# Three edits to a streaming encoder step: the first residual's place, fp32 gate columns, and a block transpose on VectorE

## The chip, the cores and the metric

One core of one Trainium2 chip. The time is device microseconds of one launch; the kernel is run several times and the median counts. Lower is better.

## What is computed

One inference step of a two-layer encoder over 320 token rows (256 of a prompt, 64 of a sample), model width 1024. A layer adds half of a SwiGLU feed-forward to the residual stream, then a mixer, then half of a second feed-forward. The mixer multiplies the normed rows by one combined matrix `w_in` (3848 columns), whose columns serve three groups of heads: a gated DeltaNet, band attention, and retention. Their outputs go through `w_out`, and the result is added to the stream. Cut to what the change touches:

```python
h = rmsnorm(x, norm_mix)
u_qkv, z, b, a, ... = split(h @ w_in)          # b and a: 4 + 4 gate columns
beta, g = sigmoid(b), -exp(a_log) * softplus(a + dt_bias)
# DeltaNet, per chunk and head: decay = cumsum(g)
A = strict_lower((k * beta) @ k.T * exp(decay_i - decay_j))
sol = solve(I + A, [v * beta, k * beta * exp(decay)])   # unit lower triangle
v_new = sol_v - sol_k @ S
S = S * exp(decay_last) + (k * exp(decay_last - decay)).T @ v_new
x = x + concat(heads) @ w_out
```

## The kernel before

The stream is held transposed in `xT` (128 partitions, 8 column blocks, 320 tokens). All large products run as three fp32r matmuls: weights and rows are split into a high and a low part, and high x high, high x low, low x high are added up in PSUM. Weights stream through units of 2048 columns: SyncE loads a unit into one of three `raw` slots, ScalarE copies the high part into `whi` (L1127, in the mixer by halves L1136), VectorE subtracts for the low part `wlo` (L1516, L1529), and TensorE multiplies. `whi` and `wlo` have two slots, so the split of unit n waits until unit n-2 has been used; the semaphore `unit_used` counts units in order.

In the mixer the order of every engine is written out by hand in four lists: `PE_WORK`, `ACT_WORK`, `DVE_WORK`, `POOL_WORK`. A step is a word such as `part:3:0` (input unit 3, first quarter) or `Z:1:8`. Each engine goes through its list in order, and steps wait on semaphores for one another.

The input units come in the order of `IN_UNITS`; unit 2 is the `tail`, 128 columns from 2048 on, of which the first eight are the gate columns. Unit n writes PSUM banks 2 and 3 where n is even, 0 and 1 where it is odd, and its first part waits for `out:n-2`, VectorE's scaled copy out of PSUM (L1688; for the tail L1674). `ba` turns the eight gate rows to token rows.

The inverse of I + A works on 32x32 diagonal blocks, per tile of tokens (tiles 0 and 1 of 128 rows, tile 2 of 64) and for four heads at once, by levels of doubling size 2, 4, 8, 16 (then 32 and 64). It needs the running inverse in two orientations, `Wt` and `Wn`, which lie side by side in the buffer `Vn`. VectorE makes `Wt` (step `W`, L1747 and L1748); TensorE makes the first `Wn` from it by products with an identity (`T1`, L919) and ScalarE copies it (`t1`, L1355). At each level TensorE forms `Y` from U and `Wn` (L940), VectorE masks it (L1752), TensorE forms `Z` from `Y` and `Wt`, once for `Wt` (L962) and once, with operands exchanged, for `Wn` (L966), and VectorE subtracts both from the pair (L1761).

After the heads come four output units. The first two are woven into the lists (`proj:0:*`, `proj:1:*`, L859 to L861) among the last steps of the DeltaNet; `Su:2` is the last state product (L788) and `Suv:2` the state update on VectorE, four instructions (L1789). The third output unit (`third_products`, L710 to L712) uses buffers of its own for its split weights (`hx` on ScalarE, `lx` on VectorE, L1652). It writes the banks that `proj:0` used, so it waits for the first residual. The residual of unit d is the function `residual(d)` (L1897), which adds the PSUM banks to `xT`:

```python
                residual(0)
                split_lo(layer, U_OUT + 3)
                residual(1)
```

These lines stand behind the whole of `DVE_WORK`, whose last words are `lx Suv:2`.

Of the kernel before, what the change touches and what calls it, by code (L numbers as in the profile page):

```python
# [94 lines left out]
part:0:0 part:0:1 stat part:0:2 bkc part:0:3 part:1:0 part:1:1 part:1:2 part:1:3 part:2:0 part:2:1 part:3:0 ba  # L95
# [3 lines left out]
part:9:2 T1:2 T1:0 T1:1 Y:2:2 Y:0:2 oB:0 pT:1 part:9:3 sB:2 Z:0:2 Z:2:2 Y:1:2 ss:1 part:10:0 sA:2 Y:2:4 Y:0:4  # L99
# [12 lines left out]
tap:1 hi:9:1 lm:2 sq:0 btv:1 lm:0 ex:1 btv:2 rn:0 t1:2 t1:0 t1:1 oBv:0 hi:10:0 pTv:1 hi:10:1 tap:4 ed rn:1  # L112
# [16 lines left out]
Suv:2  # L129
# [21 lines left out]
PER_TILE = ("vt", "D", "G", "QK", "kt", "T1", "Y", "Z", "kS", "vn", "o", "Su", "on", "btok", "ctok", "cqk", "cqx", "oC", "R",  # L151
            "eD", "lm", "t1", "y", "as", "ktv", "vtv", "vnv", "osq", "Suv", "rno", "btv", "oCv", "ug",
# [3 lines left out]
def small_uses():  # L156

    yield ("stat", 0)
    for s in PE_WORK:
        if s == ("stat",):  # L160
            yield ("stat", 1)
        elif s[0] not in ("part", "proj"):
            yield s
    yield ("stat", 2)
# [9 lines left out]
def unit_cols(u):  # L174

    if u == U_IN + TAIL:
        return KD * P
    return DOWN_K * P if any(u0 + 2 * NJ <= u < u0 + U_FFN for u0 in (U_FFN1, U_FFN2)) else SLOT
# [50 lines left out]
def build(nc, x_prompt, x_sample, state_gdn, state_conv, cache_k, cache_v, state_ret, norm_ffn1, w_g1, w_u1, w_d1,  # L229
# [4 lines left out]
    with ctx:  # L234
# [30 lines left out]
        rs = sb("rs", [P, 3])  # L265

# [88 lines left out]
        baT = rsc[0:8, 0, :]  # L355
# [48 lines left out]
        def small(key):  # L404
            return psum[:, 4 + USE[key][0], :]
# [85 lines left out]
        @block.sync  # L491
        def _(sp):
            def load(layer, u, src):

                sp.wait_ge(lo_done, layer * UNITS + u + 1)
                n = src.shape[1] * src.shape[2]
                dst = raw[:, u % RAW, 0:n].rearrange("p (k c) -> p k c", k=src.shape[1])
                sp.dma_start(dst, src).then_inc(landed[u % RAW], 16)

            def view(w, layer, row0, rows, col, cols):  # L500
                return w[layer, row0:row0 + rows, col:col + cols].rearrange("(k p) c -> p k c", p=P)

            def ffn_units(layer, u0, wg, wu, wd):
                for j in range(NJ):
                    load(layer, u0 + 2 * j, view(wg, layer, 0, D_MODEL, j * 256, 256))
                    load(layer, u0 + 2 * j + 1, view(wu, layer, 0, D_MODEL, j * 256, 256))
                for b in range(KD):
                    for r in range(2):
                        load(layer, u0 + 2 * NJ + 2 * b + r, view(wd, layer, r * DOWN_K * P, DOWN_K * P, b * P, P))

            for t in range(2):
                sp.dma_start(tok[:, t, :], x_prompt[0, t * P:(t + 1) * P, :]).then_inc(x_loaded, 16)
            sp.dma_start(tok[0:DEC, 2, :], x_sample[0]).then_inc(x_loaded, 16)
            for layer in range(DEPTH):
                ffn_units(layer, U_FFN1, w_g1, w_u1, w_d1)
                for n, (kind, _, col) in enumerate(IN_UNITS):
                    load(layer, U_IN + n, view(w_in, layer, 0, D_MODEL, col, P if kind == "tail" else 256))
# [165 lines left out]
        def _(pe):  # L683
# [122 lines left out]
            for layer in range(DEPTH):  # L806
# [13 lines left out]
                for step in PE_WORK:  # L820
                    kind, t = step[0], (step[1] if len(step) > 1 else None)
                    if kind == "part":
                        part, s = step[2], (U_IN + t) % SPLIT
                        nb = 1 if t == TAIL else 2
                        parts = PARTS * nb // 2
                        ks = KD // parts
                        if part == 0 and t >= 2:
                            pe.wait_ge(*S("unit_out", RANK["out", t - 2]))
                        if t and (part == parts // 2 or t == TAIL):
# [51 lines left out]
                    if kind == "ba":  # L881
                        pe.wait_ge(*S("unit_out", RANK["out", TAIL]))
                        for n, (c0, _, L) in enumerate(TILES):
                            mm = turn(bank[0:L, 8 * n:8 * n + 8], baT[:, c0:c0 + L])
# [30 lines left out]
                    elif kind == "T1":  # L915
                        pe.wait_ge(*S("tri_done", RANK["W", t]))
                        for h in range(H):
                            for r in quarters(L):
                                mm = pe.matmul(bank[r, h * QB:(h + 1) * QB], Wt[r, h, :], C("block_ident")[r, :],  # L919
                                               start=True, stop=True)  # L920
                        fill(mm, step)
                    elif kind == "Y":
                        s = step[2]
                        if s == LEVELS[t][0]:
                            wait_drained(pe, ("T1", t))
                        else:
                            wait_drained(pe, ("Z", t, s // 2))
# [14 lines left out]
                    elif kind == "Z":  # L942
# [16 lines left out]
                        else:  # L959
                            for h in range(H):  # L960
                                for r in quarters(L):
                                    mm = pe.matmul(bank[r, h * QB:(h + 1) * QB], Y32[r, h, :], Wt[r, h, :],  # L962
                                                   start=True, stop=True)
                            for h in range(H):
                                for r in quarters(L):
                                    mm = pe.matmul(bank[r, (H + h) * QB:(H + h + 1) * QB], Wt[r, h, :], Y32[r, h, :],  # L966
                                                   start=True, stop=True)
# [147 lines left out]
        def _(act):  # L1115
# [140 lines left out]
            for layer in range(DEPTH):  # L1256
# [8 lines left out]
                for step in ACT_WORK:  # L1265
# [86 lines left out]
                    elif kind == "t1":  # L1352
                        key = ("T1", t)
                        wait_filled(act, key)
                        me.drain(A(Wn, compact(small(key)[0:L]), ACT.Copy), key)  # L1355
# [149 lines left out]
        def _(dve):  # L1505
# [14 lines left out]
            def split_lo_half(layer, u, c, me):  # L1520
# [8 lines left out]
                ins = V.tensor_tensor(wlo[:, s, cols], raw[:, u % RAW, cols], whi[:, s, cols].bitcast(F32), ALU.subtract)  # L1529
# [92 lines left out]
            for layer in range(DEPTH):  # L1622
# [7 lines left out]

                me.do(V.memset(up[:, :, 0:PAD], 0.0), "pads_zero")
# [3 lines left out]
                for step in DVE_WORK:  # L1635
# [8 lines left out]
                    if kind == "lo":  # L1644
                        split_lo_half(layer, U_IN + t, step[2], me)
                    elif kind == "lx":
# [12 lines left out]
                    elif kind == "out":  # L1659
# [13 lines left out]
                        elif what == "tail":  # L1673
                            me.do(V.tensor_tensor(baT[:, :], src[0:8, 0, :], rstd[0:8, :], ALU.mult), "unit_out")  # L1674
# [69 lines left out]
                    elif kind == "W":  # L1744
# [3 lines left out]
                        me.do(V.tensor_tensor(Wt, Wt, blocks("block_ident", slice(0, L)), ALU.add), "tri_done")  # L1748
# [5 lines left out]
                    elif kind == "z":  # L1754
# [139 lines left out]
                def residual(d):  # L1894
                    wait_products(layer, U_OUT + d)
                    x = xT[:, 2 * d:2 * d + 2, :]
                    me.do(V.tensor_tensor(x, psum[:, 2 - 2 * (d % 2):4 - 2 * (d % 2), 0:T], x, ALU.add), "x_out")  # L1897

# [4 lines left out]
                residual(0)  # L1903
# [45 lines left out]
```

## Time and profile before

| | |
|---|---|
| median of 3 runs | 1400.56 us (1400.49 to 1400.96) |
| span of the profiled execution | 1399.9 us |
| TensorE busy | 1373.7 us, 98% |
| VectorE busy | 813.0 us, 58% |
| ScalarE busy | 673.5 us, 48% |
| GpSimd busy | 128.1 us, 9% |

Two layers make up the span; in each, some 230 us of feed-forward stand before and behind about 200 us of mixer. Matmuls overlap: a row gives each one's own duration (0.31 us for 320 columns), while they start 0.147 us apart; the pace is read from the differences of the starts. An fp32 product is two instructions in the trace. A bracket behind a timeline row is the idle time of the engine before it and what ended it.

### The profile page before, as it was taken

The numbers are of one execution on the slowest core, as the hardware profiler recorded it, in microseconds if no ns is written. First come the engines' busy times: TensorE is split into PE (matmuls) and PEld (weight loads), VectorE is DVE, ScalarE is ACT, GpSimd is POOL, SyncE is SP. The second block draws the span as 40 slices with busy tenths as digits, with TensorE's granted clock in tenths as the row PEclk, the third lists the DMA queues.
The fourth block names the chain that finished last, engine by engine and source line by source line (L and its number), as shares of the span: only waits on it lengthen the run. The fifth ranks groups of instructions, "written<-read, shape, count | busy, mean of one in ns | idle before, by whom it ended". The sixth has DMA issues, their size and how long they took to land.

```text
span 1399.9 us, 27240 instructions
## 1 busy us (share of the span) xinstructions
PE 1373.7 (98%) x11479; PEld 1336.5 (95%) x11479; DVE 813.0 (58%) x990; ACT 673.5 (48%) x837; POOL 128.1 (9%) x186
## 2 busy tenths in 40 slices
PE   6999999999999999999999999999999999999997
PEld 5999999998998999999999999999989899999997
DVE  4655544588766555554455555456878665555432
ACT  5333433377677533333343333335767754333333
POOL 0200001040003200000120000012200031000010
PEclk9999999999999999999999999999999999999999
DMA  6744445532223444435565443554422334444452
GB/s 195 236 149 149 127 140 158 163 120 81 74 92 106 144 150 150 150 112 145 166 190 187 148 146 110 154 157 149 121 63 83 102 116 139 148 148 142 127 147 72
DMA packets 228306, 191.02 MB, mean 136 GB/s; under 512 B 4077, under 2 KB 225686, under 8 KB 228214
## 3 DMA queue, kind: packets, MB, share of 16 engines
q1 hardware_dynamic: 225360, 181.94, 42.7%
q0 software_dynamic: 2416, 7.55, 1.9%
q8 instruction: 64, 1.05, 0.3%
q10 hardware_dynamic: 438, 0.25, 0.1%
q14 instruction: 28, 0.23, 0.0%
HBM read 185.71 MB, written 5.59 MB: 137 GB/s over the span
## 4 chain that ended last, share of the span: by engine, by line
PE 95%; ACT 2%; DVE 2%; DMA 1%; issue 1%; SPq 0%; DVEq 0%; ACTq 0%
PE psum L697 22%; PE psum L698 22%; PE psum L699 22%; PE psum L842 6%; PE psum L844 5%; PE psum L843 5%; PE psum L788 2%; PE psum L793 1%; DVE wlo L1516 1%; ACT whi L1127 1%; PE psum L859 1%; DMA raw<-in_w_ffn_gate 1%; PE psum L861 1%; PE psum L860 1%; PE psum L888 1%; PE psum L940 1%
## 5 line engine op out<-in xcount | busy, mean ns | idle before, releaser
L1127 ACT ACTIVATE whi<-raw 128x2048 fp32r<-128x2048 f32 (+1 forms) x155 | 262.7, 1695 | 541.7 <-PE psum L699 525.8
L1516 DVE TENSOR_TENSOR wlo<-raw,whi 128x2048 fp32r<-128x2048 f32 (+1 forms) x155 | 313.1, 2020 | 225.7 <-ACT whi L1127 225.6
L697 PE MATMUL psum<-hh,whi 128*128 128x320 f32 x1408 | 436.5, 310 | 2.7 <-DVE wlo L1516 2.3
L698 PE MATMUL psum<-hl,whi 128*128 128x320 f32 x1408 | 435.5, 309 | 0.0
L699 PE MATMUL psum<-hh,wlo 128*128 128x320 f32 x1408 | 435.4, 309 | 0.0
L697 PEld LDWEIGHTS psum<-hh,whi 128*128 128x128 f32 x1408 | 264.7, 188 | 4.6 <-DVE wlo L1516 2.5
L698 PEld LDWEIGHTS psum<-hl,whi 128*128 128x128 f32 x1408 | 264.7, 188 | 0.1
L699 PEld LDWEIGHTS psum<-hh,wlo 128*128 128x128 f32 x1408 | 264.7, 188 | 0.0
L697 PE MATMUL psum<-act_hi,whi 128*128 128x320 f32 x704 | 217.9, 309 | 0.0
L698 PE MATMUL psum<-act_lo,whi 128*128 128x320 f32 x704 | 217.4, 309 | 0.0
L699 PE MATMUL psum<-act_hi,wlo 128*128 128x320 f32 x704 | 217.4, 309 | 0.0
L842 PE MATMUL psum<-hh,whi 128*128 128x320 f32 x496 | 162.6, 328 | 0.0
L844 PE MATMUL psum<-hh,wlo 128*128 128x320 f32 x496 | 153.2, 309 | 0.0
L843 PE MATMUL psum<-hl,whi 128*128 128x320 f32 x496 | 153.1, 309 | 0.0
L698 PEld LDWEIGHTS psum<-act_lo,whi 128*128 128x128 f32 x704 | 132.4, 188 | 0.0
L697 PEld LDWEIGHTS psum<-act_hi,whi 128*128 128x128 f32 x704 | 132.4, 188 | 0.0
L699 PEld LDWEIGHTS psum<-act_hi,wlo 128*128 128x128 f32 x704 | 132.4, 188 | 0.0
L842 PEld LDWEIGHTS psum<-hh,whi 128*128 128x128 f32 x496 | 93.2, 188 | 5.7 <-issue 2.7
L843 PEld LDWEIGHTS psum<-hl,whi 128*128 128x128 f32 x496 | 93.3, 188 | 1.5 <-issue 0.5
L844 PEld LDWEIGHTS psum<-hh,wlo 128*128 128x128 f32 x496 | 93.1, 188 | 0.0
L1529 DVE TENSOR_TENSOR wlo<-raw,whi 128x1024 fp32r<-128x1024 f32 x66 | 80.9, 1225 | 16.9 <-ACT whi L1136 15.1
L1136 ACT ACTIVATE whi<-raw 128x1024 fp32r<-128x1024 f32 x66 | 69.9, 1060 | 38.7 <-PE psum L844 37.1
(338 smaller groups left out, 1432.9 us busy)
## 6 DMA issues: line engine op xcount, KB each, us to landing
raw<-in_w_ffn_gate SPq DMA_DIRECT2D x44, 1024.0 KB, 5.4
raw<-in_w_ffn_up SPq DMA_DIRECT2D x44, 1024.0 KB, 5.4
raw<-in_w_ffn_down SPq DMA_DIRECT2D x64, 704.0 KB, 4.7
raw<-in_w_in SPq DMA_DIRECT2D x30, 1024.0 KB, 5.4
raw<-in_w_out SPq DMA_DIRECT2D x8, 1024.0 KB, 5.3
bias_copies<-bias_row POOLq DMA_DIRECT2D x2, 768.0 KB, 6.5
tok<-in_x_prompt SPq DMA_DIRECT2D x2, 512.0 KB
bias<-bias_copies POOLq DMA_DIRECT2D x2, 512.0 KB, 5.3
```

Source lines behind the costliest of these rows:

```text
L697: pe.matmul(out, wh, hi[:, k0 + k, :], start=start and k == 0, stop=False)
L698: pe.matmul(out, wh, lo[:, slot[k] if slot else k0 + k, :], start=False, stop=False)
L699: mm = pe.matmul(out, wl, hi[:, k0 + k, :], start=False, stop=stop and k == nk - 1)
L788: mm = pe.matmul(bank[0:L, h * width:(h + 1) * width], lhs(h), rhs(h), start=True, stop=True)
L793: return pe.transpose(out, src, C("ident", n, n))
L842: pe.matmul(out, wh, hh[:, k, :], start=k == 0, stop=False)
L843: pe.matmul(out, wh, hl[:, k, :], start=False, stop=False)
L844: mm = pe.matmul(out, wl, hh[:, k, :], start=False, stop=k == KD - 1)
L1127: ins = A(whi[:, u % SPLIT, 0:n], raw[:, u % RAW, 0:n], ACT.Copy)
L1136: ins = A(whi[:, u % SPLIT, cols], raw[:, u % RAW, cols], ACT.Copy)
L1516: V.tensor_tensor(wlo[:, s, 0:n], raw[:, u % RAW, 0:n], whi[:, s, 0:n].bitcast(F32), ALU.subtract).then_inc(lo_done, 1)
L1529: ins = V.tensor_tensor(wlo[:, s, cols], raw[:, u % RAW, cols], whi[:, s, cols].bitcast(F32), ALU.subtract)
```

## The change

1. `residual(0)` becomes a step `res:0` of `DVE_WORK`, ahead of `Suv:2`.
2. The tail unit loads 32 columns in place of 128 and is not split. ScalarE copies it to a buffer `wt`, VectorE multiplies it by the norm's gains, and TensorE multiplies it in plain fp32 with `xT` itself: eight products, one for each block of 128 rows, dealt to the four groups of 32 PSUM partitions. The scaled copy takes all 128 partitions, and `ba` adds up the four groups by a product with stacked identities in place of a turn.
3. `T1` and `t1` go. VectorE makes `Wn` from `Wt` by its transpose of 32x32 blocks, at the end of `W` and of every `z` of levels 2 to 16; `Z` forms one orientation, and the subtract covers half the columns.

```diff
 PE_WORK = work("""
-part:0:0 ... part:1:3 part:2:0 part:2:1 part:3:0 ba
+part:0:0 ... part:1:3 tail part:3:0 ba
...
-part:9:2 T1:2 T1:0 T1:1 Y:2:2 Y:0:2 oB:0 pT:1 part:9:3 sB:2 Z:0:2 Z:2:2 Y:1:2 ss:1 part:10:0 sA:2 Y:2:4 Y:0:4
+part:9:2 Y:2:2 Y:0:2 oB:0 pT:1 part:9:3 sB:2 Z:0:2 Z:2:2 Y:1:2 ss:1 part:10:0 sA:2 Y:2:4 Y:0:4
...
-Suv:2
+res:0 Suv:2
...
     if u == U_IN + TAIL:
-        return KD * P
+        return KD * QB
...
+        wt = sb("wt", [P, KD, QB])
...
+        def halves(Vn, L):
+            flat = Vn.rearrange("p h l -> p (h l)")
+            return flat[0:L, H * QB:2 * H * QB], flat[0:L, 0:H * QB]
...
-        baT = rsc[0:8, 0, :]
+        baT = rsc[:, 0, :]
...
+                    if kind == "tail":
+                        pe.wait_ge(*S("unit_out", RANK["out", TAIL - 2]))
+                        pe.wait_ge(lo_done, layer * UNITS + U_IN + TAIL + 1 + RAW)
+                        for k in range(KD):
+                            r = slice(QB * (k % 4), QB * (k % 4) + QB)
+                            mm = pe.matmul(psum[r, 2 - 2 * (TAIL % 2), 0:T], wt[:, k, :], xT[:, k, :], start=k < 4, stop=k >= 4)
+                        mm.then_inc(unit_used, 1)
+                        continue
...
-                            mm = turn(bank[0:L, 8 * n:8 * n + 8], baT[:, c0:c0 + L])
+                            mm = pe.matmul(bank[0:L, 8 * n:8 * n + 8], baT[:, c0:c0 + L], C("block_ident")[:, 0:8],
+                                           start=True, stop=True)
...
-                    elif kind == "T1":
-                        pe.wait_ge(*S("tri_done", RANK["W", t]))
-                        for h in range(H):
-                            for r in quarters(L):
-                                mm = pe.matmul(bank[r, h * QB:(h + 1) * QB], Wt[r, h, :], C("block_ident")[r, :],
-                                               start=True, stop=True)
-                        fill(mm, step)
...
                         if s == LEVELS[t][0]:
-                            wait_drained(pe, ("T1", t))
+                            pe.wait_ge(*S("tri_done", RANK["W", t]))
...
-                            for h in range(H):
-                                for r in quarters(L):
-                                    mm = pe.matmul(bank[r, (H + h) * QB:(H + h + 1) * QB], Wt[r, h, :], Y32[r, h, :],
-                                                   start=True, stop=True)
...
+                if u == U_IN + TAIL:
+                    ins = A(wt[:, :, :].rearrange("p k c -> p (k c)"), raw[:, u % RAW, 0:unit_cols(u)], ACT.Copy)
...
+                if u == U_IN + TAIL:
+                    gains = par_all[:, layer, R_MIX:R_MIX + KD][:, :, None].to_broadcast([P, KD, QB])
+                    ins = V.tensor_tensor(wt[:, :, :], wt[:, :, :], gains, ALU.mult)
...
+                    elif kind == "res":
+                        residual(t)
...
-                        me.do(V.tensor_tensor(Wt, Wt, blocks("block_ident", slice(0, L)), ALU.add), "tri_done")
+                        me.do(V.tensor_tensor(Wt, Wt, blocks("block_ident", slice(0, L)), ALU.add))
+                        me.do(V.transpose(*halves(Vn, L)), "tri_done")
...
-                            me.drain(V.tensor_tensor(both_flat[0:L, 0:n], both_flat[0:L, 0:n], small(key)[0:L, 0:n],
-                                                     ALU.subtract), key)
+                            turned, plain = halves(Vn, L)
+                            me.do(V.tensor_tensor(plain, plain, small(key)[0:L, 0:H * QB], ALU.subtract))
+                            me.drain(V.transpose(turned, plain), key)
...
-                residual(0)
                 split_lo(layer, U_OUT + 3)
                 residual(1)
```

## Rows read from the trace of the kernel before

**Rows 1.** The page's first section: busy time, share, instructions of each engine.
```profile
PE 1373.7 (98%) x11479; PEld 1336.5 (95%) x11479; DVE 813.0 (58%) x990; ACT 673.5 (48%) x837; POOL 128.1 (9%) x186
```

**Rows 2.** Timeline, TensorE, mixer's end: start, duration, engine, line, tiles, shapes, count [idle].
```profile
451.86 1.16 PE L788 MATMUL psum<-U,kt 64*128 64x128 f32 x8
455.52 0.63 PE L710 MATMUL psum<-o_hi,whi_third 128*128 128x320 f32 x1 [2.50 <-DVE xT L1897]
...
464.24 0.31 PE L697 MATMUL psum<-o_hi,whi 128*128 128x320 f32 x1
...
471.28 0.31 PE L697 MATMUL psum<-hh,whi 128*128 128x320 f32 x1
...
1138.33 0.64 PE L710 MATMUL psum<-o_hi,whi_third 128*128 128x320 f32 x1 [2.51 <-DVE xT L1897]
```

**Rows 3.** Timeline of VectorE over the same stretch of the first layer.
```profile
449.67 0.96 DVE L1652 TENSOR_TENSOR hh<-raw,whi_third 128x768 fp32r<-128x768 f32 x1
453.11 1.50 DVE L1789 SCALAR_TENSOR_TENSOR sS<-sS,edl,psum 128x128 f32<-128x128 f32 x4 [2.48 <-PE psum L788]
454.64 0.82 DVE L1897 TENSOR_TENSOR xT<-psum,xT 128x640 f32<-128x640 f32 x1
```

**Rows 4.** Busy by stretch: us, PE, PEld, DVE, ACT, POOL, PEclk, DMA, GB/s.
```profile
455.50:458.80 3.30, 3.28 (x12) 3.28 (x13) 3.23 (x3) 1.92 (x4) 0.19 (x1) 0.50 0.56 192
464.20:471.20 7.00, 7.00 (x50) 7.00 (x49) 3.82 (x4) 3.27 (x4) 0.00 (x0) 1.00 0.14 33
1138.30:1141.50 3.20, 3.17 (x12) 3.17 (x13) 3.12 (x3) 1.86 (x3) 0.20 (x1) 0.50 0.65 219
```

**Rows 5.** Timelines of TensorE, ScalarE and VectorE around the tail unit, first layer.
```profile
269.04 0.31 PE L842 MATMUL psum<-hh,whi 128*128 128x320 f32 x1
...
272.62 0.42 PE L842 MATMUL psum<-hh,whi 128*128 128x320 f32 x1
...
269.32 2.15 ACT L1136 ACTIVATE whi<-raw 128x1024 fp32r<-128x1024 f32 x2 [4.92 <-PE psum L844]
...
270.48 1.23 DVE L1529 TENSOR_TENSOR wlo<-raw,whi 128x1024 fp32r<-128x1024 f32 x1 [3.86 <-ACT whi L1136]
271.74 0.82 DVE L1688 TENSOR_TENSOR bk<-psum,rstd 128x640 f32<-128x640 f32 x1
```

**Rows 6.** A whole fp32 product in the chain; fp32 products of 64 weight columns.
```profile
293.20 0.54 PE psum L888 x2
...
397.77 0.66 PE L1077 MATMUL psum<-pT,cv 128*64 128x128 f32 x8
```

**Rows 7.** Timeline of TensorE in the inverse, first layer.
```profile
334.45 1.02 PE L919 MATMUL psum<-cst,Vn 32*32 32x32 f32 x80
335.69 0.76 PE L940 MATMUL psum<-Vn,U 32*32 32x32 f32 x48 [0.22 <-ACT Vn L1355]
...
341.08 0.48 PE L966 MATMUL psum<-tmp,Vn 32*32 32x32 f32 x32
341.41 0.41 PE L962 MATMUL psum<-Vn,Ysb 32*32 32x32 f32 x15
...
345.64 0.71 PE L940 MATMUL psum<-Vn,U 32*32 32x32 f32 x48
```

**Rows 8.** Groups by line and shape, VectorE: count, busy us, mean ns, idle before.
```profile
L1748 DVE TENSOR_TENSOR Vn<-Vn,cst 128x128 f32<-128x128 f32 x4 | 1.2, 293 | 0.1
L1761 DVE TENSOR_TENSOR Vn<-Vn,psum 128x256 f32<-128x256 f32 x16 | 6.7, 421 | 5.1 <-PE psum L966 4.7
```

**Rows 9.** Timeline of VectorE in the inverse, first layer.
```profile
336.24 0.28 DVE L1752 TENSOR_TENSOR Ysb<-psum,cst 64x128 f32<-64x128 f32 x1 [0.75 <-PE psum L940]
...
341.67 0.42 DVE L1761 TENSOR_TENSOR Vn<-Vn,psum 128x256 f32<-128x256 f32 x1 [0.30 <-PE psum L966]
...
343.90 0.41 DVE L1761 TENSOR_TENSOR Vn<-Vn,psum 64x256 f32<-64x256 f32 x1
```

**Rows 10.** Busy by stretch, columns as in rows 4: the inverse, first layer.
```profile
334.00:394.00 60.00, 59.09 (x1410) 54.24 (x1409) 48.35 (x92) 42.07 (x78) 0.58 (x3) 1.00 0.25 73
```

More of the change, by code:

```diff
@@ L94 @@
 PE_WORK = work("""
-part:0:0 part:0:1 stat part:0:2 bkc part:0:3 part:1:0 part:1:1 part:1:2 part:1:3 part:2:0 part:2:1 part:3:0 ba
+part:0:0 part:0:1 stat part:0:2 bkc part:0:3 part:1:0 part:1:1 part:1:2 part:1:3 tail part:3:0 ba
 part:3:1 part:3:2 part:3:3 part:4:0 sB:0 sA:0 part:4:1 part:4:2 part:4:3 part:5:0 dcol part:5:1 ss:4 part:5:2
@@ L111 @@
 ex:0 rn:4 silu:3 sq:3 hi:7:0 rn:5 rn:6 eD:1 hi:7:1 hi:8:0 rn:7 tap:0 btv:0 pTv:0 hi:8:1 eD:2 hi:9:0 silu:0 lm:1
-tap:1 hi:9:1 lm:2 sq:0 btv:1 lm:0 ex:1 btv:2 rn:0 t1:2 t1:0 t1:1 oBv:0 hi:10:0 pTv:1 hi:10:1 tap:4 ed rn:1
+tap:1 hi:9:1 lm:2 sq:0 btv:1 lm:0 ex:1 btv:2 rn:0 oBv:0 hi:10:0 pTv:1 hi:10:1 tap:4 ed rn:1
 silu:1 hi:11:0 hi:11:1 ktv:0 sq:1 oBv:1 ex:2 rn:2 hi:12:0 rn:3 pTv:2 hi:12:1 oBv:2 swap:0 hi:13:0 hi:13:1 tap:5
@@ L150 @@
 LO_SLOT = {4: 6, 5: 7, 6: 0, 7: 1, 0: 2, 1: 3, 2: 4, 3: 5}
-PER_TILE = ("vt", "D", "G", "QK", "kt", "T1", "Y", "Z", "kS", "vn", "o", "Su", "on", "btok", "ctok", "cqk", "cqx", "oC", "R",
-            "eD", "lm", "t1", "y", "as", "ktv", "vtv", "vnv", "osq", "Suv", "rno", "btv", "oCv", "ug",
+PER_TILE = ("vt", "D", "G", "QK", "kt", "Y", "Z", "kS", "vn", "o", "Su", "on", "btok", "ctok", "cqk", "cqx", "oC", "R",
+            "eD", "lm", "y", "as", "ktv", "vtv", "vnv", "osq", "Suv", "rno", "btv", "oCv", "ug",
             "lmx", "U", "W", "z", "aT", "qs", "kSv", "og", "zg", "ctv", "cqv", "cqw", "qd", "Rv")
@@ L161, in small_uses @@
             yield ("stat", 1)
-        elif s[0] not in ("part", "proj"):
+        elif s[0] not in ("part", "proj", "tail"):
             yield s
@@ L516, in _ @@
                 for n, (kind, _, col) in enumerate(IN_UNITS):
-                    load(layer, U_IN + n, view(w_in, layer, 0, D_MODEL, col, P if kind == "tail" else 256))
+                    load(layer, U_IN + n, view(w_in, layer, 0, D_MODEL, col, QB if kind == "tail" else 256))
                 for d in range(4):
@@ L823, in _ @@
                         part, s = step[2], (U_IN + t) % SPLIT
-                        nb = 1 if t == TAIL else 2
-                        parts = PARTS * nb // 2
-                        ks = KD // parts
+                        nb, parts, ks = 2, PARTS, KD // PARTS
                         if part == 0 and t >= 2:
                             pe.wait_ge(*S("unit_out", RANK["out", t - 2]))
-                        if t and (part == parts // 2 or t == TAIL):
+                        if t and part == parts // 2:
                             pe.wait_ge(lo_done, layer * UNITS + U_IN + t + 1 + RAW)
@@ L1135, in split_hi_half @@
                 cols = slice(c * SLOT // 2, (c + 1) * SLOT // 2)
-                ins = A(whi[:, u % SPLIT, cols], raw[:, u % RAW, cols], ACT.Copy)
+                if u == U_IN + TAIL:
+                    ins = A(wt[:, :, :].rearrange("p k c -> p (k c)"), raw[:, u % RAW, 0:unit_cols(u)], ACT.Copy)
+                else:
+                    ins = A(whi[:, u % SPLIT, cols], raw[:, u % RAW, cols], ACT.Copy)
                 if c == 0 and u != U_IN + TAIL:
@@ L1351, in _ @@
                         me.drain(A(vb[0:L, :, :].rearrange("p h v -> p (h v)"), small(key)[0:L, :], ACT.Copy), key)
[L1352 to L1355, printed above, removed]
                     elif kind == "y":
@@ L1528, in split_lo_half @@
                     dve.wait_ge(hi_done, layer * UNITS + u + 1)
-                ins = V.tensor_tensor(wlo[:, s, cols], raw[:, u % RAW, cols], whi[:, s, cols].bitcast(F32), ALU.subtract)
+                if u == U_IN + TAIL:
+                    gains = par_all[:, layer, R_MIX:R_MIX + KD][:, :, None].to_broadcast([P, KD, QB])
+                    ins = V.tensor_tensor(wt[:, :, :], wt[:, :, :], gains, ALU.mult)
+                else:
+                    ins = V.tensor_tensor(wlo[:, s, cols], raw[:, u % RAW, cols], whi[:, s, cols].bitcast(F32), ALU.subtract)
                 if half:
@@ L1629, in _, with residual @@
                 dve.wait_ge(consts_loaded, 16)
+                def residual(d):
+                    wait_products(layer, U_OUT + d)
+                    x = xT[:, 2 * d:2 * d + 2, :]
+                    me.do(V.tensor_tensor(x, psum[:, 2 - 2 * (d % 2):4 - 2 * (d % 2), 0:T], x, ALU.add), "x_out")
                 me.do(V.memset(up[:, :, 0:PAD], 0.0), "pads_zero")
@@ L1673, in _ @@
                         elif what == "tail":
-                            me.do(V.tensor_tensor(baT[:, :], src[0:8, 0, :], rstd[0:8, :], ALU.mult), "unit_out")
+                            me.do(V.tensor_tensor(baT[:, :], src[:, 0, :], rstd[:, :], ALU.mult), "unit_out")
                         else:
@@ L1759, in _ @@
                         else:
-                            both_flat, n = Vn.rearrange("p h l -> p (h l)"), 2 * H * QB
-                            me.drain(V.tensor_tensor(both_flat[0:L, 0:n], both_flat[0:L, 0:n], small(key)[0:L, 0:n],
-                                                     ALU.subtract), key)
+                            turned, plain = halves(Vn, L)
+                            me.do(V.tensor_tensor(plain, plain, small(key)[0:L, 0:H * QB], ALU.subtract))
+                            me.drain(V.transpose(turned, plain), key)
                     elif kind == "aT":
@@ L1892, in _ @@
                         me.do(V.tensor_tensor(tmp[:, 6 + t, 0:T], tmp[:, 6 + t, 0:T], gc[:, t, :], ALU.mult), "c_gated")
[L1894 to L1897, printed above, removed]
                 def next_rows(d):
```

## The prediction

> **What bounds the kernel now.** I read the page's busy table first: TensorE is busy 1373.7 us, 98% of the span [rows 1], so a microsecond counts only if TensorE gets it back. Where it is idle, or slow, comes from its timeline and from the granted clock by stretch. Two places matter. At the end of each layer's mixer TensorE waits 2.50 and 2.51 us for the first residual, L1897 [rows 2], and right behind that wait the granted clock is 0.50, the lower of its two levels, where it is 1.00 a few microseconds later [rows 4]. In the triangular inverse TensorE is not idle but spends its time on small 32x32 products [rows 7]. The third place, the gate columns ("tail"), looks like 24 matmuls of pure TensorE time; reading ScalarE's and VectorE's timelines beside it shows that they have a cover [rows 5]. I take the three edits one by one.
>
> **First residual ahead of the last state update.** Before: TensorE ends Su:2 at about 453.0 (eight products from 451.86 on, 1.16 us [rows 2]); VectorE then does the four state updates of Suv:2 (453.11, 1.50 us) and only then the residual (454.64, 0.82 us [rows 3]); the third output unit starts at 455.52 [rows 2]. Yet the residual needs only proj:0:7. In the order of TensorE, six matmuls of proj:1:7 and the eight of Su:2 follow proj:0:7, so it is done at about 451.86 - 6 x 0.147 = 451.0 (0.147 us is the pace of full-clock matmuls: 48 from 464.24 to 471.28 [rows 2]). VectorE is free from 450.63 (lx ends, 449.67 + 0.96 [rows 3]). So the residual runs from about 451.1 to 452.0, before TensorE ends Su:2 at 453.0: a spare of 1.0 us. The idle 2.50 and 2.51 us go.
> The clock goes with them. The 48 matmuls of the third unit took 455.52 to 464.24 = 8.72 us, the next 48, at clock 1.00, took 7.04 [rows 2]. The excess of 1.68 us lies where the clock is 0.50 [rows 4]. Without the idle stretch I expect full clock, so 2.50 + 1.68 = 4.18 us in the first layer, about the same in the second (2.51 + 1.6, taken as 4.1). What is late next: the residual of unit 1 and the split of unit 3 move behind Suv:2 (now 453.11 to 454.6), then 2.3 and 0.82 us, ready at about 457.8, and TensorE asks for them only at 453.0 + 7.04 = 460.0. Nothing takes the stall's place. Queued behind the moved wait on VectorE is only Suv:2, which could not start before 453.1 anyway; the store of the state by GpSimd hangs on Suv:2 and keeps its time. No DMA issue is moved. Sum: **8.3 us**; bounds 5.0 (the idle alone, if the clock still falls) and 8.4.
>
> **Gate columns.** Removed: 24 matmuls of 320 columns from 269.04 to 272.6 [rows 5]. Added: eight fp32 products of 32 weight columns, dealt to four column groups. One full fp32 product of 323 columns takes 0.54 us [rows 6]; eight one behind the other are 4.3 us. That column groups run beside each other is seen at half width: eight fp32 instructions of 64 weight columns, alternating between halves, take 0.66 us with their latency, where eight at full width (Su:2) take 1.16 [rows 2, 6]. So 2.2 us at two abreast, 1.1 at four; I take 1.1 to 2.2, and 4.3 as the bound above.
> But part:3:0, the next step, cannot start earlier. It needs the halves of unit 3 and bank pair 0, which unit 1 fills. The chain from the end of unit 1: ScalarE's high half from 269.32, VectorE's low half 270.48 to 271.71, then out:1 271.74 to 272.56, and part:3:0 at 272.62 [rows 5]. None of these three steps changes, and their order on VectorE does not either. The tail matmuls ended at 272.56 too: today both paths tie. So the shorter tail turns into an idle TensorE of 0.5 to 2.0 us and yields **0**. Bounds per layer: -0.1 (a tie that loosens) to +0.9 (4.3 in place of 3.5). The smaller split, copy and DMA of this unit lie off this chain.
>
> **Inverse.** Removed on TensorE: T1 for three tiles, from 334.45 until Y:2:2 starts at 335.69 = 1.24 us, 0.22 of it a wait for ScalarE; and the second orientation of Z at levels 2, 4, 8, 16: from 341.08 to 341.41 = 0.33 us for a full tile [rows 7], eight times a layer, and four times about 0.2 (estimate: half as many products) for the short one. Gross: 1.24 + 8 x 0.33 + 4 x 0.2 = 4.7 us a layer, all on the path.
> Added on VectorE: 15 block transposes of 128 columns a layer; the twelve subtracts fall from 256 to 128 columns. No row shows a transpose. Nearest: an elementwise instruction of 128x128 takes 0.29, one of 128x256 0.42 us [rows 8]; I take 0.29 plus 0.03 between instructions, with 0.2 and 0.6 as bounds. The Trainium skill (VectorE: DVE Perf Modes, section The three transpose paths) gives 311 ns for 128x128 in bf16; by that figure VectorE's addition would be larger by 15 x 0.02 = 0.3 us a layer, still under cover; no run yet shows it. By my price VectorE gets 15 x 0.32 - 12 x 0.13 = 3.2 us more a layer, in a stretch where it is idle 60.0 - 48.35 = 11.65 us [rows 10].
> Where it shows nevertheless: Y:2:4 waits for z:2:2. TensorE gets there 1.24 + 0.33 + 0.2 earlier, at 343.9 instead of 345.64 [rows 7]. VectorE ends z:2:2 at 344.31 now; three transposes and two pairs add 1.3, and its waits of 0.75 and 0.30 before it go [rows 9], so 344.6: TensorE waits 0.7 us. Behind that, TensorE's later arrivals find VectorE ahead again, mostly. Net 4.7 - 0.7 = **4.0 us a layer, 8.0 in all**; bounds 1.5 a layer (transposes of 0.6: VectorE's addition 15 x 0.63 - 1.6 = 7.9 us, against 11.65 - 4.7 = 7 of slack, much of it in the wrong place) and 4.7.
>
> **Sum.** Against the profiled execution, whose span is 1399.9 us: 1399.9 - 8.3 - 0 - 8.0 = 1383.6. The median of the runs, 1400.56, lies 0.7 above that span, so **1384.3 us**.
>
> **Rivals.**
> 1. *The short tail lowers the clock.* TensorE idle for 2.50 us was followed by clock 0.50 in both layers [rows 2, 4]; the tail leaves up to 2.0 us idle before part:3:0. If the clock falls there, each event costs about 1.6 us (as after the stall): 1385.9 or 1387.5. For it: nearly as long an idle. Against: shorter, and none if the column groups run only two abreast. The Trainium skill (TensorE: Matmul & The Clock Gate, section HAM oscillation) says that idle stretches between bursts of matmuls bring the clock back down; the stall's rows agree, the tail's length is open.
> 2. *VectorE takes the inverse's place.* Transposes of 0.6 us, or waits on ScalarE's halves, give back 2.5 us a layer: 1384.3 + 5 = 1389.3. For it: VectorE is at 81% in that stretch [rows 10], and its order is fixed. Against: its price would have to double.
> 3. *Column groups do not overlap:* 4.3 us of tail, 1384.3 + 1.8 = 1386.1. The half-width row speaks against.
> 4. *Slower:* the same mechanism as in 2, priced so that the whole kernel loses. The stage lengthens when VectorE's addition passes its 11.65 us of idle time less some 3.5 of gaps between its 92 instructions (0.04 each, an estimate); to lose also the 4.15 of the residual and 0.1% a layer (1.4), a layer needs 8.2 + 5.6 = 13.8 us more, a transpose of (13.8 + 1.6)/15 = 1.0 us, three and a half times the nearest row. At 1.2 us: 15 x 1.2 - 1.6 = 16.4, 8.2 over, less 4.15, twice: 1400.6 + 8.1 = 1408.7.
>
> **How the numbers follow.** Forecast as summed 0.66; rival 1 0.13; rival 2 0.13; rival 3 0.04; rival 4 0.02; something unnamed near no change 0.02. The range reaches from 1382.0 (no give-back in the inverse, 1.4 less, the tail's tie loosened, 0.2, the residual at its upper bound, 0.1, and half a microsecond for the second layer's stretches that I took to be like the first's) to 1390.0, which takes in rivals 1 to 3. A measurement of this kernel can tell about 0.2% from no change: faster 0.96, same 0.02, slower 0.02.
>
> **What would show it.** Right: no wait before L710 and 48 matmuls in 7.0 us with clock 1.00; part:3:0 again 3.4 us after the end of unit 1, with an idle TensorE before it; Y:2:4 waiting for a transpose; part:14:0 about 4 us earlier relative to unit 1. Wrong: a clock of 0.50 in part:3:0, a transpose above 0.5 us, a tail above 3.5 us, or a new wait on the residual.

## The result and the profile after

The changed kernel takes **1390.67 us** (median of four runs, 1388.17 to 1393.10) against 1400.57 of the kernel before: ratio 0.993, 95% interval 0.9918 to 0.9941. It is faster, by 9.9 us; the forecast was 1384.3 with a range up to 1390.0, so 6.4 us of the expected gain are missing, and the time lies 0.7 us above the range. The profiled execution is the longest of the four, 1393.1 us with a span of 1391.2; what it shows of the clock is therefore the bad end.

The busy table of after, to set beside [rows 1]: TensorE lost 810 instructions and 9.8 us of busy time, VectorE gained 5.3 us.

```profile
PE 1363.9 (98%) x10669; PEld 1324.8 (95%) x10669; DVE 818.3 (59%) x1020; ACT 670.5 (48%) x831; POOL 127.1 (9%) x186
```

**The mixer's end** went as forecast. Timelines of TensorE and then VectorE, first layer (start, duration, what; idle time before in brackets):

```profile
450.44 0.31 PE L873 MATMUL psum<-o_hi,wlo 128*128 128x320 f32 x1
450.68 1.16 PE L794 MATMUL psum<-U,kt 64*128 64x128 f32 x8
451.76 0.41 PE L716 MATMUL psum<-o_hi,whi_third 128*128 128x320 f32 x1
...
458.98 0.31 PE L703 MATMUL psum<-o_hi,whi 128*128 128x320 f32 x1
...
466.02 0.31 PE L703 MATMUL psum<-hh,whi 128*128 128x320 f32 x1
...
449.98 0.82 DVE L1639 TENSOR_TENSOR xT<-psum,xT 128x640 f32<-128x640 f32 x1 [0.54 <-PE psum L873]
451.93 1.50 DVE L1802 SCALAR_TENSOR_TENSOR sS<-sS,edl,psum 128x128 f32<-128x128 f32 x4 [1.12 <-PE psum L794]
```

The residual (449.98 to 450.80) now runs beside the last matmuls of proj:1:7 (the last starts at 450.44) and is over before TensorE ends Su:2, and the third output unit follows Su:2 with no idle time; its 48 matmuls take 451.76 to 458.98, 7.22 us, where they took 8.72 [rows 2], and the next 48 take 7.04.

**Around the gate columns** the time went elsewhere. Timelines of TensorE, ScalarE and VectorE in the first layer, then TensorE in the second:

```profile
269.33 1.28 PE L857 MATMUL psum<-xT,wt 128*32 128x320 f32 x16
272.82 0.63 PE L846 MATMUL psum<-hh,whi 128*128 128x320 f32 x1 [2.20 <-DVE bk L1700]
273.25 0.47 PE L847 MATMUL psum<-hl,whi 128*128 128x320 f32 x1
...
276.19 0.52 PE L896 MATMUL psum<-cst,rsc 128*128 128x8 f32 x4
...
269.52 3.23 ACT L1141 ACTIVATE whi<-raw 128x1024 fp32r<-128x1024 f32 x3 [5.56 <-PE psum L848]
...
270.68 1.23 DVE L1534 TENSOR_TENSOR wlo<-raw,whi 128x1024 fp32r<-128x1024 f32 x1 [5.30 <-ACT whi L1141]
271.94 0.82 DVE L1700 TENSOR_TENSOR bk<-psum,rstd 128x640 f32<-128x640 f32 x1
...
947.07 1.28 PE L857 MATMUL psum<-xT,wt 128*32 128x320 f32 x16
950.55 0.41 PE L846 MATMUL psum<-hh,whi 128*128 128x320 f32 x1 [2.20 <-DVE bk L1700]
...
952.18 0.47 PE L847 MATMUL psum<-hl,whi 128*128 128x320 f32 x1
```

The tail takes 1.28 us with its latency, near the 1.1 reckoned for four products abreast, and TensorE then stands still for 2.20 us in either layer, because hi:3:0, lo:3:0 and out:1 end no earlier than before [rows 5]. What follows runs at half clock. Busy time by stretch; the column after POOL is the granted clock:

```profile
272.85:276.15 3.30, 3.30 (x12) 3.30 (x13) 2.89 (x3) 1.38 (x2) 0.00 (x0) 0.50 0.16 27
455.50:458.80 3.30, 3.30 (x24) 3.30 (x23) 3.12 (x6) 1.87 (x3) 0.07 (x1) 1.00 0.76 238
952.10:955.40 3.30, 3.30 (x16) 3.25 (x15) 2.61 (x9) 0.00 (x0) 0.00 (x0) 0.50 0.59 176
955.40:958.80 3.40, 3.40 (x15) 3.40 (x14) 1.23 (x2) 0.00 (x0) 0.00 (x0) 0.50 0.67 202
```

The clock of 0.50 has left the mixer's end (455.50) and come back behind the tail: 12 matmuls of part:3:0 take 3.30 us, and in the second layer the low stretch is twice as long and starts only about 1.5 us behind the idle time, part:3:0 having begun at full clock (its first matmul takes 0.41 us, not 0.63; at 952.18 the matmuls take 0.47). Over the four executions the mean clock and the time go together: 0.998 with 1388.17 us, 0.997 with 1389.57, 0.995 with 1391.77, 0.994 with 1393.10.

**In the inverse** two new waits stand. TensorE's and VectorE's timelines, first layer:

```profile
334.52 0.39 PE L846 MATMUL psum<-hh,whi 128*128 128x320 f32 x1
...
343.70 0.81 PE L901 MATMUL psum<-tmp,cst 128*128 128x323 f32 x2 [1.12 <-DVE prob L1832]
...
384.12 0.44 PE L946 MATMUL psum<-Vn,U 32*32 32x32 f32 x16 [0.51 <-DVE aT L1780]
...
393.79 0.42 PE L846 MATMUL psum<-hh,whi 128*128 128x320 f32 x1
...
342.04 1.23 DVE L1534 TENSOR_TENSOR wlo<-raw,whi 128x1024 fp32r<-128x1024 f32 x1
343.30 0.35 DVE L1832 SCALAR_TENSOR_TENSOR prob<-psum,bias 64x192 f32<-64x192 f32 x1
...
383.37 0.69 DVE L1780 TENSOR_TENSOR aT<-psum,lm 128x512 f32<-128x512 f32 x1
```

The first is ss:1, which takes over a PSUM bank that VectorE's sBv:2 (343.30) has to empty, and sBv:2 stands behind lo:10:0. The second is Y:2:16, whose bank aT:1 (383.37) has to empty. From part:9:2 to part:14:0 this layer takes 334.52 to 393.79, 59.27 us; before it took 332.52 to 395.14, 62.62. The gain is 3.35 us, not 4.0. VectorE's groups by line and shape (count, busy us, mean ns, idle before) give the two prices that [rows 8] could only bound:

```profile
L1775 DVE STREAM_TRANSPOSE Vn<-Vn 128x128 f32<-128x128 f32 x16 | 5.0, 312 | 0.6
L1774 DVE TENSOR_TENSOR Vn<-Vn,psum 128x128 f32<-128x128 f32 x16 | 4.6, 288 | 1.0 <-PE psum L968 0.5
```

### The profile page after: what moved, and what is told of

The parts are those of the page before. It is cut to its first block, busy times and chain, and to the rows that moved or that the text cites. A ratio compares the mean times of both kernels' runs of the same rounds, so it can differ in the third digit from the quotient of the medians.

```text
span 1391.2 us, 25632 instructions
## 1 busy us (share of the span) xinstructions
PE 1363.9 (98%) x10669; PEld 1324.8 (95%) x10669; DVE 818.3 (59%) x1020; ACT 670.5 (48%) x831; POOL 127.1 (9%) x186
## 4 chain that ended last, share of the span: by engine, by line
PE 91%; DVE 5%; ACT 2%; DMA 1%; issue 1%; SPq 0%; DVEq 0%; ACTq 0%
PE psum L703 22%; PE psum L705 22%; PE psum L704 22%; PE psum L846 5%; PE psum L848 5%; PE psum L847 5%; PE psum L794 2%; PE psum L799 1%; DVE wlo L1517 1%; ACT whi L1129 1%; PE psum L871 1%; DMA raw<-in_w_ffn_gate 1%; PE psum L873 1%; PE psum L872 1%; PE psum L901 1%
```

## Experiments

**The three edits apart.** Theory A: the residual and the inverse do about what was forecast, and the short tail costs clock. Rival B: the tail is free, and the inverse gave little because VectorE took its place. Each edit alone on the kernel before, and the residual and the inverse together (the changed kernel with the old tail).

e1_residual, the residual alone:
```diff
-Suv:2
+res:0 Suv:2
...
-                residual(0)
                 split_lo(layer, U_OUT + 3)
```


> The kernel before with the residual's edit alone. Theory A (the gate columns' idle stretch costs clock, the other two edits do about what was forecast): 1400.6 - 8.3 = 1392.3 us, the third output unit starts without a wait, at clock 1.00. Rival C (the clock behind the old stall falls anyway, so only the 2 x 2.5 us of idle time come back): 1395.6 us.

Measured: 1393.10 us (1392.60 to 1393.41), ratio 0.9946, interval 0.9933 to 0.9959, so 7.6 us gained. The third output unit runs at clock 1.00 in both layers; by stretch:

```profile
452.20:455.40 3.20, 3.20 (x23) 3.20 (x23) 2.90 (x5) 2.88 (x4) 0.79 (x1) 1.00 0.99 328
...
1130.70:1133.90 3.20, 3.20 (x22) 3.20 (x23) 2.97 (x5) 2.81 (x4) 0.79 (x1) 1.00 1.04 344
```

Theory A came within 0.8 us; rival C (5.0 us) is out.

e2_inverse, the inverse alone:
```diff
-part:9:2 T1:2 T1:0 T1:1 Y:2:2 ...
+part:9:2 Y:2:2 ...
...
+                        me.do(V.transpose(*halves(Vn, L)), "tri_done")
...
-                            for h in range(H):
-                                for r in quarters(L):
-                                    mm = pe.matmul(bank[r, (H + h) * QB:(H + h + 1) * QB], Wt[r, h, :], Y32[r, h, :],
-                                                   start=True, stop=True)
...
+                            me.do(V.tensor_tensor(plain, plain, small(key)[0:L, 0:H * QB], ALU.subtract))
+                            me.drain(V.transpose(turned, plain), key)
```


> The kernel before with the inverse's edit alone. Theory A: the two traces, compared at the start of part:14:0, give 3.35 us a layer, so 1400.6 - 6.7 = 1393.9 us, with the 2.50 us stall and its half clock at the mixer's end still there. Rival B (VectorE takes the inverse's place, and it is there that the forecast was too high by 6.4 us): 1400.6 - (8.0 - 6.4) = 1399.0 us.

Measured: 1396.26 us (1395.79 to 1397.46), ratio 0.997, interval 0.9958 to 0.9982, so 4.4 us gained: between A's 6.7 and B's 1.6. Neither forecast was met. The mixer's end keeps its stall of 2.50 us and its half clock in both layers.

e3_tail, the gate columns alone:
```diff
-... part:1:3 part:2:0 part:2:1 part:3:0 ba
+... part:1:3 tail part:3:0 ba
...
+                            mm = pe.matmul(psum[r, 2 - 2 * (TAIL % 2), 0:T], wt[:, k, :], xT[:, k, :], start=k < 4, stop=k >= 4)
```


> The kernel before with the gate columns' edit alone. Theory A: what is missing in the changed kernel lies here, 1390.7 - (1400.6 - 8.3 - 6.7) = 5.1 us over the kernel before, 1405.7 us (from 1402 to 1409, by how long the clock stays low), with about 2.2 us of idle TensorE ahead of part:3:0 and clock 0.50 in part:3:0 and behind. Rival B (the tail is free, as forecast): 1400.6 us.

Measured: 1404.07 us (1401.44 to 1406.49), ratio 1.0023, interval 1.0014 to 1.0033: 3.4 us slower than before. The edit that was priced at nothing is a loss on its own. Its trace has the 2.2 us wait ahead of part:3:0 in both layers and clock 0.50 behind it; by stretch, the first layer's tail, then the mixer's end of the first layer, the second layer's tail, the mixer's end of the second:

```profile
271.95:275.25 3.30, 3.08 (x11) 3.08 (x12) 3.11 (x4) 1.60 (x3) 0.00 (x0) 0.50 0.11 13
...
457.50:460.80 3.30, 2.79 (x19) 2.79 (x20) 3.23 (x3) 1.87 (x3) 0.68 (x1) 1.00 0.75 260
...
958.05:961.35 3.30, 3.30 (x16) 3.25 (x15) 2.40 (x7) 0.23 (x1) 0.00 (x0) 0.50 0.47 121
...
1142.40:1145.60 3.20, 3.20 (x13) 3.20 (x14) 3.13 (x3) 1.88 (x4) 0.00 (x0) 0.50 0.47 144
```

The second row is worth a look: this kernel still has the stall of the residual (it ends at 458.01), and its 2.50 us of idle time are not followed by half clock in the first layer.

e4_no_tail, residual and inverse together:
```diff
-... part:1:3 tail part:3:0 ba
+... part:1:3 part:2:0 part:2:1 part:3:0 ba
```


> The changed kernel with the gate columns as before: the residual's and the inverse's edits together. Theory A: 1400.6 - 8.3 - 6.7 = 1385.6 us, no stretch of clock 0.50 behind the gate columns, and less spread between runs than the changed kernel's 4.9 us. Rival B (the tail is free, the inverse gave less): 1390.7 us, as the changed kernel.

Measured: 1388.29 us (1387.57 to 1390.27), ratio 0.9914, interval 0.9901 to 0.9926. The gain of 12.4 us is that of e1 and e2 together (7.6 + 4.4). It is 2.4 us below the changed kernel: two of three edits are better than three. Its trace has no low clock in either mixer. So of the missing 6.4 us, some 2.4 are the tail's and 4.0 belong to the other two edits. The 2.4 is loose, since the four times of the changed kernel lie 4.9 us apart; that the tail costs time at all rests more on e3_tail and on the matched traces below.

**Is it the clock?** Two kernels keep TensorE at work in the gap and change nothing else; the gate products are issued three times and twice.
```diff
-                        for k in range(KD):
+                        for k in 3 * tuple(range(KD)):
                             r = slice(QB * (k % 4), QB * (k % 4) + QB)
```


> The changed kernel with its eight gate products issued three times in a row (the last pass overwrites the others, the result stays the same), so that TensorE works in most of the 2.2 us in which it waited ahead of part:3:0; nothing else changes. Theory A (the gate columns cost clock, because TensorE stands still): no stretch of clock 0.50 behind the gate columns, 1388.3 us as with the old gate columns, spread under 2.5 us. Rival D (they cost time in another way, such as the order of out:1 and out:2 or the copies): 1390.7 us as the changed kernel, with its spread of 4.9 us.

> The changed kernel with its eight gate products issued twice in a row (three times in e5_fill): about 1.3 us of idle TensorE ahead of part:3:0 instead of 2.2 or 0.5. Theory A1 (the clock falls by how long TensorE stands still, and 1.3 us is little enough): 1388.5 us, no stretch of clock 0.50. Theory A2 (any idle stretch of this size can lower it): between 1388.5 and 1390.7 us, with half-clock stretches in some of the executions.

Measured: three times 1388.50 us (1388.34 to 1390.16), twice 1388.46 us (1388.29 to 1388.91). More work, and 2.2 us less time than the changed kernel. TensorE's timeline and its stretches with three passes, and with two:

```profile
269.27 3.44 PE L857 MATMUL psum<-xT,wt 128*32 128x320 f32 x48
272.75 0.42 PE L846 MATMUL psum<-hh,whi 128*128 128x320 f32 x1
...
272.80:276.20 3.40, 3.40 (x24) 3.36 (x25) 3.22 (x5) 2.50 (x3) 0.00 (x0) 1.00 0.14 12
952.40:955.80 3.40, 3.40 (x25) 3.40 (x25) 2.23 (x7) 0.00 (x0) 0.00 (x0) 1.00 0.90 291
```
```profile
269.16 2.36 PE L857 MATMUL psum<-xT,wt 128*32 128x320 f32 x32
272.65 0.41 PE L846 MATMUL psum<-hh,whi 128*128 128x320 f32 x1 [1.13 <-DVE bk L1700]
...
272.80:276.20 3.40, 3.40 (x25) 3.36 (x26) 3.23 (x6) 1.40 (x2) 0.00 (x0) 1.00 0.21 25
952.40:955.80 3.40, 3.40 (x25) 3.40 (x25) 2.11 (x7) 0.00 (x0) 0.00 (x0) 1.00 0.88 290
```

part:3:0 starts when it did in the changed kernel (272.82), so the path to it is not shorter; only the speed behind it differs, and behind the tail the clock stays at 1.00 in both kernels and both layers. Matched matmul for matmul, the profiled execution of the changed kernel falls behind the filled one by 1.57 us between part:3:0 and ba in the first layer (ba at 276.19 against 274.62) and by 3.0 more behind the second tail (4.54 in all at an attention product, 963.32 against 958.78), and nowhere else. The two executions differ by as much, 1393.1 - 1388.4 = 4.7 us. Theory A holds and rival D falls. A1 fits, and of A2 nothing is seen in the four executions with two passes.

**Taking the gap away.** The gate columns no longer use the split buffers, but the units behind them still waited for the buffer that unit 1 occupies. Here unit 3 takes the free one:
```diff
+def slot_of(layer, u):
+
+    return (u + layer + (u > U_IN + TAIL)) % SPLIT
...
-                act.wait_ge(unit_used, layer * UNITS + u + 1)
+                act.wait_ge(unit_used, layer * UNITS + u + (u not in (U_IN + TAIL + 1, U_IN + TAIL + 2)))
...
-                    ins = A(whi[:, u % SPLIT, cols], raw[:, u % RAW, cols], ACT.Copy)
+                    ins = A(whi[:, slot_of(layer, u), cols], raw[:, u % RAW, cols], ACT.Copy)
```


> The changed kernel, in which the units behind the gate columns take the split buffer that these no longer use: the halves of unit 3 are made while unit 1 is multiplied, and only out:1 stands between unit 1 and part:3:0. Theory A: part:3:0 starts about 1.1 us after the end of unit 1 instead of 3.4, no clock of 0.50 behind it: 1388.3 - 2 x 2.3 = 1383.7 us. Rival E (the halves are late for another reason, the raw weights or ScalarE's order, and the idle stretch stays): 1390.7 us.

Measured: 1384.54 us (1383.86 to 1385.46), ratio 0.9885 to the kernel before, interval 0.987 to 0.990; **this beats both kernels**, the changed one by 6.1 us. TensorE's timeline, first layer:

```profile
269.12 1.28 PE L862 MATMUL psum<-xT,wt 128*32 128x320 f32 x16
270.34 0.42 PE L851 MATMUL psum<-hh,whi 128*128 128x320 f32 x1
...
272.20 0.72 PE L901 MATMUL psum<-cst,rsc 128*128 128x8 f32 x6
```

part:3:0 starts 2.41 us earlier than with the filled gap (272.75), 0.15 of which it already had at the tail's start (269.12 against 269.27); no wait stands before it, and the clock is 1.00. Only now does the shorter tail shorten anything: 2.3 to 2.4 us a layer in the traces, as theory A had it.

**The inverse: a bank wait, an order, or VectorE's sum?** First, ss:1 and part:10:0 exchanged on TensorE, on the changed kernel and on e6_slots:
```diff
-part:9:2 Y:2:2 Y:0:2 oB:0 pT:1 part:9:3 sB:2 Z:0:2 Z:2:2 Y:1:2 ss:1 part:10:0 sA:2 Y:2:4 Y:0:4
+part:9:2 Y:2:2 Y:0:2 oB:0 pT:1 part:9:3 sB:2 Z:0:2 Z:2:2 Y:1:2 part:10:0 ss:1 sA:2 Y:2:4 Y:0:4
```


> The changed kernel with one step of TensorE's order exchanged: part:10:0 ahead of ss:1, whose PSUM bank is drained only at 343.7. Theory A (1.1 us of the inverse's missing gain is this bank wait): part:10:0 starts at about 343.35 instead of 344.11, 0.76 us a layer, 1390.7 - 1.5 = 1389.2 us. Rival F (VectorE's load sets the stage, the wait moves to the next step): 1390.7 us, with a new wait of about 0.7 us before Y:2:4 or part:10:1.

> The two edits of e6_slots and e7_ss together. Theory A: 1383.7 - 1.5 = 1382.2 us. Rivals E and F together: 1390.7 us.

Measured: on the changed kernel 1393.80 us (1392.33 to 1396.29), its executions at mean clocks of 0.993 to 0.995, so this time tells more of the tail's clock than of the exchange. On e6_slots, free of that, 1384.81 us (1384.58 to 1385.20) against 1384.54: nothing. In both traces part:9:2 to part:14:0 takes 59.7 to 59.8 us, 0.4 to 0.5 more than without the exchange (59.2 to 59.4). TensorE's list of waits there (total, times, longest) shows why: ss:1 no longer waits, but part:10:0 does, for lo:10:0, and pT:2 later (the first and the last row).

```profile
PE psum L851 <- DVE wlo L1539: 1.7, 2, 0.9
...
PE psum L804 <- DVE prob L1849: 0.9, 2, 0.5
```

Then VectorE's order, on e6_slots and in two steps: the steps on which TensorE waits ahead of the two channels of conv:1 (3.5 us), then also lo:10:1 and sAv:2, with hi:11:0 and hi:11:1 ahead of silu:1 on ScalarE. VectorE's line of the list, from e6_slots to the second step:
```diff
-pr:1 nk:0 y:2:2 conv:1:0 y:0:2 out:8 lo:10:0 sBv:2 z:0:2 conv:1:1 z:2:2 y:1:2 nk:1 lo:10:1 sAv:2 lo:11:0 ...
+pr:1 nk:0 y:2:2 y:0:2 out:8 lo:10:0 sBv:2 z:0:2 z:2:2 y:1:2 lo:10:1 sAv:2 conv:1:0 conv:1:1 nk:1 lo:11:0 ...
```


> e6_slots with VectorE's order changed in one place: the steps for which TensorE waits (y:0:2, out:8, lo:10:0, sBv:2, z:0:2, z:2:2, y:1:2) ahead of the two channels of conv:1, instead of behind and between them. Theory F (VectorE is full from about 336 to 346 us and sets this stretch, and the exchange on TensorE only moved the wait): neither ss:1 nor part:10:0 nor Y:2:4 waits any more, 1.1 us a layer, 1384.5 - 2.2 = 1382.3 us. Rival G (VectorE's total work sets the stage, whatever its order): 1384.5 us, with the 1.1 us before a later step (part:10:2, Y:0:8 or pT:2).

> e9_due with two more steps ahead of conv:1 on VectorE, lo:10:1 and sAv:2 (the one on which kt:0 waited 1.2 us in e9_due), and on ScalarE hi:11:0 and hi:11:1 ahead of silu:1, which now comes later. Theory F (it is the order that costs the 1.1 us, one wait behind the other): no wait before kt:0, 1384.5 - 2.2 = 1382.3 us. Rival G (VectorE's sum of work sets the stage, every order moves the wait on): 1384 to 1386 us, with a wait of 0.5 us or more at a step behind kt:0.

Measured: 1385.70 us (1385.13 to 1385.80) and 1386.59 us (1385.79 to 1387.60), both a little slower than 1384.54. TensorE's waits in the first and the longest wait of VectorE in this stretch, then the same of the second:

```profile
PE psum L804 <- DVE prob L1829: 2.4, 2, 1.2
...
PE psum L804 <- DVE prob L1849: 1.0, 2, 0.5
...
346.72 1.23 DVE L1539 TENSOR_TENSOR wlo<-raw,whi 128x1024 fp32r<-128x1024 f32 x1 [0.73 <-ACT whi L1146]
```
```profile
PE psum L1044 <- DVE Ysb L1770: 3.0, 2, 1.5
...
PE psum L804 <- DVE prob L1849: 1.0, 2, 0.5
...
342.05 0.29 DVE L1827 SCALAR_TENSOR_TENSOR prob<-psum,bias 128x128 f32<-128x128 f32 x1 [0.98 <-PE psum L1026]
```

Wherever the order lets TensorE through, it stands 0.9 to 1.5 us at another step that needs VectorE (ss:1, part:10:0, kt:0, oB:1). Theory F's gain is out for these orders. G (VectorE's sum of work) fits the times but is not shown: in both kernels VectorE itself now waits in this stretch (0.28 and 0.73 us for ScalarE's halves in the first, 0.27 for them and 0.98 for TensorE in the second, where e6_slots has no wait over 0.14 before 349 us), so an order without these waits might still gain. That was not tried.

Last, the price of VectorE's time: every transpose twice.
```diff
+                        me.do(V.transpose(*halves(Vn, L)))
                         me.do(V.transpose(*halves(Vn, L)), "tri_done")
...
-                            me.drain(V.transpose(turned, plain), key)
+                            me.do(V.transpose(turned, plain))
+                            me.drain(V.transpose(turned, plain), key)
```


> e6_slots with each of the 15 block transposes of a layer issued twice in a row: 15 x 0.33 = 5.0 us more on VectorE a layer, the same result. Theory F (VectorE sets parts of this stage, TensorE others; VectorE is busy 54.0 of 60 us there): half or more of it shows, 2.5 to 4 us a layer, 1389.5 to 1392.5 us. Rival (the transposes lie under cover, as the forecast had it but for 0.7 us a layer): at most 1 us a layer, 1385.5 to 1386.5 us.

Measured: 1395.30 us (1392.65 to 1395.77), 10.8 us more than e6_slots, more than either theory said. Part of it may be clock again (0.995 in four of the five executions, 0.997 in the profiled one, which is 8.8 us above that of e6_slots). In the profile, part:9:2 to part:14:0 takes 3.80 us longer in the first layer (63.03 against 59.23) and 3.73 in the second, of the 5.0 added (15 x 0.33, the pauses between instructions included): three quarters of what is put on VectorE here shows in the time. Not all of that is VectorE's load. Two of TensorE's waits in the first layer are for the doubled transposes themselves, the last link of the chain that TensorE waits on there; TensorE's timeline:

```profile
334.31 0.45 PE L951 MATMUL psum<-Vn,U 32*32 32x32 f32 x32 [1.00 <-DVE Vn L1767]
...
345.05 0.69 PE L951 MATMUL psum<-Vn,U 32*32 32x32 f32 x48 [0.50 <-DVE Vn L1782]
```

## Why the prediction was wrong, step by step

- **What bounds the kernel** was right: TensorE, and a microsecond counts only if TensorE gets it back. All that failed are places where it did not.
- **Residual, 8.3 us: right in mechanism, a little large.** It runs in the spare time that was named, with no new wait. In the two profiles the kernel with this edit alone gains 9.1 us, 0.7 of which it already had at part:14:0 of the first layer, so 8.4 for the edit; the medians give 7.6. The term of the clock (1.68 and 1.6) went into the sum in full, and only the lower bound leaves it out; in e3_tail the same 2.50 us stall was followed by clock 1.00 in one layer.
- **Gate columns, 0 us: wrong, and the first of the two failed steps.** The timing of the step was right throughout: 1.28 us of tail within the 1.1 to 2.2 forecast, part:3:0 at 3.49 us behind the tail's start where it was 3.58, an idle TensorE between (2.20 us, 0.2 more than the 2.0 allowed). What failed is "the shorter tail turns into an idle TensorE of 0.5 to 2.0 us and yields 0": idle time off the path was taken as free, while the residual's stall, hardly longer, was charged for its clock in the part just above. It was rival 1, given 0.13, at 1.6 us an event. It costs 2.2 us by the medians (e5_fill against the changed kernel) and 3.4 on the kernel before; in the profiled execution 1.57 and 3.0. The rule of the Trainium skill named there (TensorE: Matmul & The Clock Gate, section HAM oscillation: idle stretches between bursts of matmuls bring the clock back down) agrees in kind with the rows of the tail. That 2.20 us can be enough, and that it is not always, these rows show and that section does not: in e7_ss the same 2.20 us stand ahead of part:3:0 in both layers, the first is followed by clock 1.00 and only the second by 0.50.
- **Inverse, 8.0 us: 4.4 alone, 4.8 on top of the residual; the second failed step.** The gross was right. Between e1_residual and e4_no_tail, which have no low clock in this stage, the steps by which matching matmuls draw apart, the pause at L962 left out, sum to 4.7 us in the first layer, or 5.0 if steps under 0.15 us are counted too. So, nearly, was the price of a transpose (0.31 for 0.29 forecast; the 311 ns that the Trainium skill gives for bf16, VectorE: DVE Perf Modes, section The three transpose paths, is what fp32 took here, 312). What failed is "TensorE's later arrivals find VectorE ahead again, mostly", with 0.7 us of give-back at Y:2:4. TensorE gives back 1.1 us at ss:1 and 0.5 at Y:2:16 and, by the same two counts, some 0.4 to 0.7 in small pauses, against 0.6 that it wins as the pause at L962 goes; e1 to e4, part:9:2 to part:14:0, gives 3.1 us (62.55 to 59.45) and 2.6 (62.00 to 59.41). I read VectorE's 11.65 us of idle time [rows 10] as cover. In the changed kernel it is busy 53.4 of the 59.27 us, the rest being mostly the short pauses between 113 instructions; between 336 and 346 us its timeline shows no wait, and in e10_twice further work there is paid at three quarters. This is rival 2 at the forecast price of a transpose, not at the doubled one that I thought it needed.
- These two profiles give 5.7 us for both layers where the medians of the same kernels give 4.8; the first load is the rest of what separates the two traces, as TensorE waits for it 7.6 us in the one and 9.2 in the other, and 1392.60 - 1388.45 + 1.6 = 5.75. How long it was in the other executions of the medians is not known.
- **The range** took rivals 1 and 2 one at a time. Both came true in part: 1384.3 + 0.7 (residual, 8.3 - 7.6) + 3.2 (inverse, 8.0 - 4.8) + 2.4 (tail) = 1390.6. Its upper end of 1390.0 should have allowed both, some 1392.5 by their own prices (1384.3 + 3.2 + 5.0).
- **Signs to look for:** no wait before L710's successor L716, clock 1.00 and part:3:0 at its old distance were met; 48 matmuls took 7.2 us for 7.0; part:14:0 came 3.35 us earlier for 4; Y:2:4 did not wait; and the sign against, a clock of 0.50 in part:3:0, was there.

## What to carry to other kernels

Work that only fills a wait of TensorE may still have a use: before you shorten it, find what the wait is for and shorten that first (here the buffer that unit 3 waited for), or the idle time can come back with half clock behind it, as it did here at 2.2 us. When work moves from TensorE to another engine, the cover is not that engine's idle time over the stage but its slack at each step on which TensorE waits; a trial with the moved work doubled prices the next microsecond put there, load and longer chain together. A range should hold the case in which two likely rivals come true together.

## What the runs showed of the hardware

- Eight fp32 products of 32 weight columns in four column groups: three passes end 1.08 us apart (32 instructions in 2.36 us, 48 in 3.44), so a pass of 16 instructions costs 1.08 us, where eight full-width products one behind the other would take 4.3 (an estimate from [rows 6]).
- A VectorE transpose of 128x128 fp32 by 32x32 blocks takes 312 ns, beside 288 for a subtract of that size; that of 64x128 takes hardly less (303, the changed kernel).
- Idle TensorE of 2.2 to 2.5 us was followed by half clock in some stretches and executions and not in others, for some 3.3 or 6.7 us, in one case starting about 1.5 us after work had resumed; after 1.13 us at the tail, and after 1.51 us ahead of oB:1 in e11_due2, no low clock was seen. What decides between them was not settled here.
